# A streaming encoder layer on eight cores: q kept by 32 tokens within each head, row maxima ahead of low parts, the last roots spread once, the MLP norm taken out of the square

## The chip, the cores and the metric

One Trainium2 chip, all 8 cores. Each core runs the same program on its own 256 prompt tokens and 4 sample tokens, with no exchange between cores. The metric is the device time of the slowest core in microseconds. The kernel before takes 339.33 us, the median of three runs (338.92 to 339.47).

## The reference, cut to what matters

```python
h = x + ((sigmoid(gp) * pool(xp) + sigmoid(ga) * (attn(q, k, v) @ w_attn_up)) @ w_out)
h = h + square(relu(rmsnorm(h) @ w_up)) @ w_down
y = rmsnorm_final(h)
# xp, q, k, v, gp, ga = split(rmsnorm(x) @ w_in)
# rmsnorm(x) = x * rsqrt(mean(x*x) + 1e-6) * g      (mean over the 1024 features of a token)
# attn: 8 query heads, 2 key/value heads of 64, a learned sink per head, partial rotary,
#       a frame reads its own chunk of 64 and the chunk before
```

D_MODEL is 1024, the MLP's inner width 4096, and everything is float32. A factor that belongs to a token alone commutes with a product over features, and relu(r*z)^2 = r^2 * relu(z)^2 for positive r. Both facts are used by the kernel, the second one by the change.

## The kernel before, in words

Features lie on the 128 partitions and tokens in the free dimension (260 columns per core, 352 with the halo and all sample tokens). Float32 precision is made from three products of rounded operands: every weight tile and every activation is split into a high part (ScalarE, a copy with rounding) and a low part (VectorE, the difference), and `tile_passes` (L360 to L362) issues high by high, high by low and low by high.

The weights come as 106 units of 128x1024 (list `UNITS`): four q units, k, v, gate gp 0, four pool inputs xp, gates gp 1 to 7 (units 11 to 17), gates ga 0 to 4 (units 18 to 22), then the attention up-projection (ao), out, 32 up units and 8 times 4 down units. A unit is 24 matmuls. SyncE loads the units into seven buffers (`load_unit`, L328); ScalarE splits five ahead (`split_high`, L556), VectorE four ahead (`split_low`, L743). Each engine walks the same list in its own `step(u)`, and everything else is hung at a unit's number: `SCORES_AT`, `PROBS_AT`, `VALUES_AT`, `POOLED_AT`, `ROTATE_AT`. The order within one engine is the program's order, so a wait holds up everything written behind it on that engine. Products are summed in four PSUM banks in turn.

Attention runs between the units 12 and 22. For each of four chunks and the sample tokens (c = 4): `scores(c)` on TensorE (L469, for the sample L463 and L464), `row_max(c)` on VectorE (L802 to L805), `exps(c)` on ScalarE (L616, L618), `norm_probs(c)` on VectorE (L810 to L813), `transpose_probs(c)` on TensorE (L486, L482), `copy_probs(c)` on ScalarE, `mix_values(c)` on TensorE (L500, L497), then `attn_high(c)` on ScalarE and `attn_low(c)` on VectorE. Scores of a chunk wait for the exponentials of the chunk before, values for the low part of the chunk before. q is rotated by VectorE (`rotate`, L784) into `qbuf[P, N, NJ]`, token by token with the four heads innermost, so each rotation writes every fourth element. GpSimd multiplies the rotation's angles (L967, L969) and then does the pooling windows.

The MLP norm: TensorE sums squares over partitions into every row (`sum_squares`, L436) behind unit up 1, ScalarE takes the root (L581), VectorE the reciprocal (L773), and each up tile is `max(z, 0) * r` in one VectorE instruction (L875), squared by ScalarE (L676, L677). Down tiles are added to the residual by VectorE (L880).

The end: the last down tile is added in two column halves. ScalarE squares each (L591), TensorE sums them with the tokens on partitions (L541), ScalarE takes the roots (L593), VectorE inverts them (L930), and TensorE spreads them over all partitions twice (L549): once for VectorE, which scales six tiles from PSUM (L936, L939), and once for ScalarE, which copies them to SBUF (`rms_f`) for GpSimd, which scales two tiles (L1000). SyncE issues the stores of VectorE's tiles (L352), ScalarE the store of GpSimd's (L725).

A table of ScalarE's functions is loaded automatically ahead of the first function that is not in the one loaded. The trace has three such loads: for Sqrt at L701 (the front), for Tanh at L659 (the gates) and for Sqrt at L581 (the MLP root).

## Time and profile before

| what | value |
|---|---|
| runs, median (lowest to highest) | 339.33 us (338.92 to 339.47) |
| the profiled execution | 337.8 us, span of its slowest core 336.1 us |
| spans of the cores | 335.4 (core 5) to 336.1 us (core 3); core 0 335.9, core 1 335.6, core 6 335.7 |
| mean granted TensorE clock | 0.961 to 0.969 |
| TensorE busy | 325.9 us, 97% |
| VectorE, ScalarE, GpSimd busy | 220.8, 176.2, 45.4 us |
| chain that ended last | PE 78%, DVE 8%, issue 6%, ACT 4%, DMA 2% |

The span runs from the first to the last instruction of a core; the rest of an execution's time lies around it. PE stands for TensorE, DVE for VectorE, ACT for ScalarE, POOL for GpSimd, SP for SyncE. Matmuls overlap in the array, so busy time overstates them, and the distance from one start to the next is the better measure. An ACTq or SPq row is the issue of a DMA.

### The profile page before, as it was taken

The numbers are of one execution on the slowest core, as the hardware profiler recorded it, in microseconds if no ns is written. First come the engines' busy times: TensorE is split into PE (matmuls) and PEld (weight loads), VectorE is DVE, ScalarE is ACT, GpSimd is POOL, SyncE is SP. The second block draws the span as 40 slices with busy tenths as digits, with TensorE's granted clock in tenths as the row PEclk, the third lists the DMA queues.
The fourth block names the chain that finished last, engine by engine and source line by source line (L and its number), as shares of the span: only waits on it lengthen the run. The fifth ranks groups of instructions, "written<-read, shape, count | busy, mean of one in ns | idle before, by whom it ended". The sixth has DMA issues, their size and how long they took to land.

```text
span 336.1 us, 6386 instructions; the slowest of 8 cores (335.4 to 336.1 us)
## 1 busy us (share of the span) xinstructions
PE 325.9 (97%) x2611; PEld 320.9 (95%) x2611; DVE 220.8 (66%) x340; ACT 176.2 (52%) x319; POOL 45.4 (14%) x63
## 2 busy tenths in 40 slices
PE   8999999999999999999999999999999999999983
PEld 8899999898999999999999999999999999999983
DVE  1795999988578979758666666777445444444302
ACT  4784835676545657567555555555344344434100
POOL 0000699994200000000000000000000000000001
PEclk9988999999999998899899999999999999999995
DMA  7999766433357667638645555565555655530004
GB/s 173 299 337 311 203 192 209 136 101 103 105 185 200 224 197 213 180 117 238 202 149 177 188 182 185 187 189 189 187 189 180 194 176 179 162 112 2 0 0 129
DMA packets 19229, 57.84 MB, mean 172 GB/s; under 512 B 2944, under 2 KB 4960, under 8 KB 19200
## 3 DMA queue, kind: packets, MB, share of 16 engines
q1 hardware_dynamic: 17568, 56.19, 53.9%
q10 hardware_dynamic: 1632, 1.24, 1.4%
q8 instruction: 21, 0.34, 0.4%
q14 instruction: 8, 0.07, 0.1%
HBM read 56.13 MB, written 1.39 MB: 171 GB/s over the span
## 4 chain that ended last, share of the span: by engine, by line
PE 78%; DVE 8%; issue 6%; ACT 4%; DMA 2%; ACTq 1%; POOLq 0%; SPq 0%
PE prod L360 23%; PE prod L361 23%; PE prod L362 23%; DVE wsplit L743 3%; DMA head_raw<-head 2%; DVE qbuf L784 1%; ACT pr L616 1%; ACT wsplit L556 1%; PE prod L380 1%; PE prod L385 1%; PE prod L388 1%; PE rest L380 1%; PE rest L385 1%; PE rest L388 1%; DVE pr L813 1%
## 5 line engine op out<-in xcount | busy, mean ns | idle before, releaser
L556 ACT ACTIVATE wsplit<-raw 128x1024 fp32r<-128x1024 f32 (+1 forms) x100 | 102.9, 1033 | 90.0 <-PE prod L362 89.1
L743 DVE TENSOR_TENSOR wsplit<-raw,wsplit 128x1024 fp32r<-128x1024 f32 (+1 forms) x100 | 121.0, 1211 | 29.8 <-PE prod L362 29.8
L360 PE MATMUL prod<-nH,wsplit 128*128 128x260 f32 (+1 forms) x408 | 118.1, 290 | 0.0
L361 PE MATMUL prod<-nL,wsplit 128*128 128x260 f32 (+1 forms) x408 | 116.5, 286 | 0.0
L362 PE MATMUL prod<-nH,wsplit 128*128 128x260 f32 (+1 forms) x408 | 115.9, 284 | 0.0
L360 PEld LDWEIGHTS prod<-nH,wsplit 128*128 128x128 f32 x408 | 77.8, 191 | 0.7
L362 PEld LDWEIGHTS prod<-nH,wsplit 128*128 128x128 f32 x408 | 78.0, 191 | 0.0
L361 PEld LDWEIGHTS prod<-nL,wsplit 128*128 128x128 f32 x408 | 77.9, 191 | 0.0
L360 PE MATMUL prod<-hidH,wsplit 128*128 128x260 f32 x256 | 72.4, 283 | 0.0
L362 PE MATMUL prod<-hidH,wsplit 128*128 128x260 f32 x256 | 72.4, 283 | 0.0
L361 PE MATMUL prod<-hidL,wsplit 128*128 128x260 f32 x256 | 72.1, 282 | 0.0
L360 PEld LDWEIGHTS prod<-hidH,wsplit 128*128 128x128 f32 x256 | 48.2, 188 | 0.0
L362 PEld LDWEIGHTS prod<-hidH,wsplit 128*128 128x128 f32 x256 | 48.1, 188 | 0.0
L361 PEld LDWEIGHTS prod<-hidL,wsplit 128*128 128x128 f32 x256 | 48.1, 188 | 0.0
L1000 POOL TENSOR_TENSOR hT<-hT,rms_f 128x520 f32<-128x520 f32 x1 | 1.3, 1280 | 242.9 <-ACT rms_f L556 242.9
L875 DVE SCALAR_TENSOR_TENSOR relu<-prod,rms_h 128x260 f32<-128x260 f32 x32 | 13.7, 428 | 18.6 <-PE prod L362 18.6
L362 PE MATMUL prod<-midH,wsplit 128*128 128x260 f32 x64 | 18.7, 293 | 0.0
L360 PE MATMUL prod<-midH,wsplit 128*128 128x260 f32 x64 | 18.7, 293 | 0.0
L361 PE MATMUL prod<-midL,wsplit 128*128 128x260 f32 x64 | 18.7, 292 | 0.0
L743 DVE TENSOR_TENSOR hidL<-relu,hidH 128x260 fp32r<-128x260 f32 x32 | 13.7, 429 | 7.4 <-ACT relu L677 7.4
L880 DVE TENSOR_TENSOR hT<-hT,prod 128x260 f32<-128x260 f32 (+2 forms) x9 | 3.5, 394 | 21.9 <-PE prod L362 21.9
L576 ACT ACTIVATE sq<-hT 128x260 f32<-128x260 f32 x15 | 6.2, 413 | 15.7 <-DVE hT L880 15.7
(146 smaller groups left out, 413.5 us busy)
## 6 DMA issues: line engine op xcount, KB each, us to landing
raw<-weights SPq DMA_DIRECT2D x92, 512.0 KB, 3.8
head_raw<-head SPq DMA_DIRECT2D x7, 384.0 KB, 12.3
raw<-weights SPq DMA_DIRECT2D x8, 320.0 KB, 2.8
xT<-x ACTq DMA_DIRECT2D x4, 176.0 KB, 8.8
xT<-x SPq DMA_DIRECT2D x4, 176.0 KB, 12.5
y<-hT SPq DMA_DIRECT2D x2, 260.0 KB, 3.2
head_raw<-head SPq DMA_DIRECT2D x2, 192.0 KB, 4.4
rope<-tables SPq DMA_DIRECT2D x1, 352.0 KB, 15.2
```

The lines of the kernel that those rows point to most:

```text
L360: nc.tensor.matmul(out, wh, high, start=first, stop=False)
L361: nc.tensor.matmul(out, wh, low, start=False, stop=False)
L362: return nc.tensor.matmul(out, wl, high, start=False, stop=last)
L380: nc.tensor.matmul(bank(*PRODUCTS[u]), weight(u, 0), nH[:, k, columns(u)], start=first, stop=False)
L385: nc.tensor.matmul(bank(*PRODUCTS[u]), weight(u, 1), nH[:, k, columns(u)], start=False, stop=False)
L388: ins = nc.tensor.matmul(bank(*PRODUCTS[u]), weight(u, 0), nL[:, k, columns(u)], start=False, stop=last)
L556: return nc.scalar.activation(out, in_, ACT.Copy, scale=scale)
L576: nc.scalar.activation(sq[:, k, :], hT[:, k, :], ACT.Square).then_inc(s_sq.sem, 1)
L616: nc.scalar.activation(pr[0:rows, c % 2, i * w:(i + 1) * w], score[0:rows, i * KV // n, at:at + w], ACT.Exp, bias=negm[0:rows, i:i + 1], s ...
L743: return tt(out, x, f(high), ALU.subtract)
L875: stt(out=relu[:, m % 2, :], in0=bank(kind, m), scalar=0.0, in1=rms_h[:, :], op0=ALU.max, op1=ALU.mult).then_inc(s_relu.sem, 1)
L880: tt(hT[:, m, cols], hT[:, m, cols], bank(kind, m)[:, cols], ALU.add).then_inc(s_down.sem, 1)
```

## The change

Seven edits are made together.

1. `qbuf` is laid out in blocks of 32 tokens, and within a block head by head. Rotations write runs of 32; score rows are now head-major within a block of 32 tokens, and the sinks, the attention's high and low parts follow (`heads_apart`, `mixed_rows`). The sample's four tokens are added by one more instruction.
2. The turning of chunk 0's probabilities moves from unit 14 to 15, its values from 15 to 16.
3. On VectorE, row maxima come ahead of the low parts of the attention output.
4. The MLP's up tiles are `max(z, 0)` alone; the sum of squares is turned into 1/(mean + eps) by VectorE after unit up 3 with no root (`INVERT_H_AT`), and each down tile is multiplied by it before the residual add.
5. The low part of unit up 4's weights is made in its ordinary place, since VectorE no longer waits for a root there.
6. The last roots are spread once, not twice, and the copy for GpSimd is gone. All five pieces of y are scaled by VectorE; SyncE issues three stores and ScalarE two.
7. TensorE runs 8 products whose result is never read ahead of the last sums, and 4 ahead of the spreading (`keep_awake`).

```diff
-PROBS_AT = [14, 16, 18, 19, 20]
-VALUES_AT = [15, 17, 19, 20, 21]
+PROBS_AT = [15, 16, 18, 19, 20]
+VALUES_AT = [16, 17, 19, 20, 21]
+INVERT_H_AT = 3
-SCALED = [(0, 2, "vector"), (2, 4, "vector"), (5, 7, "gpsimd"), (4, 5, "vector"), (7, 8, "vector")]
+SCALED = [(0, 1), (1, 3), (3, 5), (5, 7), (7, 8)]
+KEEP_AWAKE = [8, 4]
+BLOCK = P // NJ
...
-        qbuf = own("qbuf", [P, N, NJ])
+        qbuf = own("qbuf", [P, NJ * N])
+        q_blocks = qbuf[:, 0:NJ * MAIN].rearrange("p (b j n) -> p b j n", j=NJ, n=BLOCK)
+        q_sample = qbuf[:, NJ * MAIN:].rearrange("p (j n) -> p j n", j=NJ)
...
+            def keep_awake(gap):
+                u = len(UNITS) - 1
+                for _ in range(KEEP_AWAKE[gap]):
+                    nc.tensor.matmul(prod[0][:, 0:N], split_of(u, 0)[:, 0:P], hidH[:, 0, :], start=True, stop=True)
...
+            keep_awake(0)
             for i in range(len(GROUPS_AT)):
                 if i < len(HALVES):
                     pe.wait_ge(*s_sq.at("last", i))
...
+            keep_awake(1)
             pe.wait_ge(*s_ftinv.at())
-            for wide in (rms_wide, rms_wide_again):
...
-                act.wait_ge(*s_wide.at(1))
-                copy(rms_f[:, :], rms_wide_again).then_inc(s_wide_copied.sem, 1)
...
-                if (kind, m) == ("up", 0):
-                    root("h")
...
+            def invert_mean_square_h():
+                dve.wait_ge(*s_sum.at("h"))
+                link(nc.vector.tensor_scalar(inv_h[:, :], squares_sum[:, 0:N], 1.0 / D, EPS, op0=ALU.mult, op1=ALU.add))
+                nc.vector.reciprocal(inv_h[:, :], inv_h[:, :]).then_inc(s_inv_h.sem, 1)
...
-                tt(kT[:, :] if i == NJ else qbuf[:, :, i], q, pair, ALU.add).then_inc(s_rot.sem, 1)
+                tt(q_blocks[:, :, i, :], by_block(q), by_block(pair), ALU.add).then_inc(s_rot.sem, 1)
+                if i == NJ - 1:
+                    tt(q_sample, qk_raw[:, 0:NJ, MAIN:N], partner[:, 0:NJ, MAIN:N], ALU.add)
...
-                if (kind, m) == ("up", 0):
-                    split_low(u + LOW_AHEAD)
-                    invert("h")
-                    dve.wait_ge(*s_r.at("h"))
...
-                    stt(out=relu[:, m % 2, :], in0=bank(kind, m), scalar=0.0, in1=rms_h[:, :], op0=ALU.max,
-                        op1=ALU.mult).then_inc(s_relu.sem, 1)
+                    nc.vector.tensor_scalar(relu[:, m % 2, :], bank(kind, m), 0.0, None, ALU.max).then_inc(s_relu.sem, 1)
...
                     for cols in parts:
-                        tt(hT[:, m, cols], hT[:, m, cols], bank(kind, m)[:, cols], ALU.add).then_inc(s_down.sem, 1)
+                        link(tt(relu[:, m % 2, cols], bank(kind, m)[:, cols], inv_h[:, cols], ALU.mult))
+                        tt(hT[:, m, cols], hT[:, m, cols], relu[:, m % 2, cols], ALU.add).then_inc(s_down.sem, 1)
...
                 for c in range(CHUNKS + 1):
+                    if u == SCORES_AT[c]:
+                        row_max(c)
+                for c in range(CHUNKS + 1):
                     if u == VALUES_AT[c]:
                         attn_low(c)
-                    if u == SCORES_AT[c]:
-                        row_max(c)
...
-            pool.wait_ge(*s_wide_copied.at())
```

## Rows read from the trace of the kernel before

**Rows 1.** Stages of core 3: us, then each engine's busy time, clock, DMA

```profile
52.00:92.00 40.00, 38.71 (x326) 35.15 (x327) 33.58 (x61) 26.43 (x81) 28.14 (x42) 1.00 0.42 124
145.00:241.00 96.00, 96.00 (x789) 96.00 (x788) 66.08 (x98) 55.44 (x98) 0.00 (x0) 0.97 0.57 182
241.00:325.60 84.60, 84.57 (x708) 84.35 (x706) 36.27 (x39) 31.69 (x39) 0.00 (x0) 1.00 0.40 125
```

**Rows 2.** Products alone in two equal stretches: busy (x count), granted clock, DMA

```profile
125.60:140.70 15.10, 15.10 (x115) 0.81 0.74 226
171.00:186.10 15.10, 15.10 (x129) 1.00 0.56 176
```

**Rows 3.** Timeline of TensorE around two late instructions: start, us, instruction, [idle before]

```profile
58.30 0.28 PE L362 MATMUL prod<-nH,wsplit 128*128 128x260 f32 x1
59.23 0.66 PE L486 MATMUL rest<-cst,pr 128*128 128x128 f32 x4 [0.65 <-DVE pr L813]
59.82 0.72 PE L469 MATMUL rest<-kT,qbuf 64*128 64x128 f32 x8
...
75.55 0.60 PE L486 MATMUL rest<-cst,pr 128*128 128x128 f32 x4
76.69 0.24 PE L463 MATMUL rest<-kT,qbuf 64*16 64x32 f32 x4 [0.55 <-ACT columns L618]
```

**Rows 4.** Timeline of VectorE in the attention stage

```profile
42.31 2.14 DVE L784 TENSOR_TENSOR qbuf<-qk_raw,partner 128x260 f32<-128x260 f32 x2
50.03 0.51 DVE L784 TENSOR_TENSOR kT<-qk_raw,partner 128x352 f32<-128x352 f32 x1
57.63 0.27 DVE L810 TENSOR_TENSOR columns<-columns 128x4 f32<-128x4 f32 x1 [0.24 <-ACT columns L618]
60.79 0.68 DVE L803 TENSOR_REDUCE columns<-rest 128x4 f32<-128x512 f32 x1
61.50 0.70 DVE L804 SCALAR_TENSOR_TENSOR columns<-columns,nsink 128x4 f32<-128x4 f32 x1
73.36 0.63 DVE L743 TENSOR_TENSOR attL<-rest,attH 128x256 fp32r<-128x256 f32 x1 [1.00 <-ACT attH L556]
```

**Rows 5.** Timeline of ScalarE in the same stage

```profile
54.15 0.35 ACTq L606 DMA_DIRECT2D k_new<-kT  x1
56.00 0.37 ACT L616 ACTIVATE pr<-rest,columns 128x128 f32<-128x128 f32 x1 [1.49 <-DVE columns L805]
62.44 0.37 ACT L616 ACTIVATE pr<-rest,columns 128x128 f32<-128x128 f32 x1 [0.62 <-DVE columns L805]
```

**Rows 6.** Groups by form: count, busy us, mean ns, idle before

```profile
L773 DVE RECIPROCAL rms_h<-rms_h 128x260 f32<-128x260 f32 x1 | 1.8, 1778 | 2.8 <-ACT rms_h L581 2.8
```

**Rows 7.** Timeline of TensorE at the end

```profile
326.47 0.83 PE L541 MATMUL rest<-ones,sq 128*128 128x1 f32 x6 [0.90 <-ACT sq L591]
```

**Rows 8.** Timelines of the other engines at the end, core 3

```profile
325.70 0.49 DVE L880 TENSOR_TENSOR hT<-hT,prod 128x128 f32<-128x128 f32 x2 [10.37 <-PE prod L362]
327.34 0.26 ACT L593 ACTIVATE rms_t<-rest,eps 128x3 f32<-128x3 f32 x1 [0.72 <-PE rest L541]
329.34 1.64 DVE L936 TENSOR_TENSOR hT<-hT,rest 128x520 f32<-128x520 f32 x3 [1.53 <-PE rest L549]
331.09 1.28 POOL L1000 TENSOR_TENSOR hT<-hT,rms_f 128x520 f32<-128x520 f32 x1 [242.89 <-ACT rms_f L556]
332.40 0.34 ACTq L725 DMA_DIRECT2D y<-hT  x1
```

**Rows 9.** The same VectorE group on core 5

```profile
328.20 1.64 DVE L936 TENSOR_TENSOR hT<-hT,rest 128x520 f32<-128x520 f32 x3 [0.92 <-PE rest L549]
```

**Rows 10.** Timeline of ScalarE at the MLP root

```profile
143.03 1.28 ACT L581 ACT_TABLE_LOAD   x1
145.18 0.48 ACT L581 ACTIVATE rms_h<-rest,eps 128x260 f32<-128x260 f32 x1 [0.87 <-PE rest L436]
```

More of the change, by code:

```diff
@@ L292, in build @@
         s_ft, s_ftroot, s_ftinv = (Signal(f"token_{n}", [()]) for n in ("squares_summed", "roots_taken", "roots_inverted"))
-        s_wide, s_wide_copied = Signal("roots_widened", [(0,), (1,)]), Signal("wide_roots_copied", [()])
-        s_y = {eng: Signal(f"y_normed_{eng}", [(i,) for i, scaled in enumerate(SCALED) if scaled[-1] == eng]) for eng in ("vector", "gpsimd")}
+        s_wide, s_y = Signal("roots_widened", [()]), Signal("y_normed", [(i,) for i in range(len(SCALED))])
         def bank_read(p):
@@ L466, in scores @@
                     for pair in range(2):
-                        at = c * CH + pair * (P // NJ)
-                        q = tokens_of(rows, at, at + P // NJ)
+                        at = (2 * c + pair) * P
+                        q = qbuf[rows, at:at + P]
                         ins = nc.tensor.matmul(score[:, g, pair * P:(pair + 1) * P], q,
@@ L715, in _ @@
                 qk_copy(i)
-            root("x")
+            root_x()
             qk_copy(NJ)
@@ L721, in _ @@
                 step(u)
[L722 to L724 removed]
+            for i, (lo, hi) in enumerate(SCALED):
+                if i % 2 == 1:
+                    act.wait_ge(*s_y.at(i))
                     act.dma_start(y[:, lo:hi, :], hT[:, lo:hi, :]).then_inc(y_out, 16)
@@ L1079 @@
     rows = np.arange(P)
-    sink_cols = [s[g, rows % NJ] for g in range(KV) for pair in range(2)]
-    sink_cols += [s[g, rows % NJ] for g in range(KV)]
+    sink_cols = [s[g, rows // (P // NJ)] for g in range(KV) for pair in range(2)]
+    sink_cols += [s[g, rows // OWN % NJ] for g in range(KV)]
     vectors = np.concatenate([by_tile(a(norm_mix)[0]), by_tile(a(pool_scale)[0]), by_tile(a(norm_mlp)[0]),
```

90 lines of the change are left out of this document (45 added, 45 removed).

## The prediction

> **What bounds the kernel now.** I read the cores first (clocks and spans are alike, 335.4 to 336.1 us), then the busy time by stage, then the timeline of TensorE wherever a stage has idle time in it, then what released each late instruction, and last the final 11 us of every engine. By stage [rows 1], TensorE is busy all 96.00 us of the MLP up phase and 84.57 of 84.60 us of the down phase. Only the stage of attention has a gap, 38.71 busy of 40.00, and the end beyond 325.6 us has no products left. So work saved on VectorE or ScalarE is worth nothing unless it removes one of the few stalls of TensorE before 325.6 us or shortens the dependent chain after it. Products of 260 columns start 15.10/129 = 0.117 us apart at the full granted clock [rows 2].
>
> The stalls, one by one [rows 3]. After unit 14 the last product starts at 58.30 and the turning of the probabilities at 59.23: 0.93 apart, of which 0.12 is issue, so 0.81 us of stall, released by the normed probabilities of VectorE. After unit 18 the turning starts at 75.55 and the sample's scores at 76.69, 1.14 later; the same pair lies 59.82 - 59.23 = 0.59 apart where nothing waits, so 0.55 us of stall, released by the exponentials of ScalarE. Together 1.36 us. The idle time of the stage, 1.29 us, leaves under 0.1 for all others [rows 1, 3].
>
> **Part by part.** (a) *q by 32 tokens within each head.* Before, each of the four rotations writes q at a stride of four: 2.14 us for two [rows 4]; the key's rotation writes 352 columns in one run and takes 0.51. I take 0.35 for a q rotation now, since it writes runs of 32, bounds 0.35 (the key's, scaled to 256) and 1.07 (no gain). VectorE gets back 4 x 0.7 less one short extra add of the sample's 16 columns, about 2.6 us. It is over 5 us behind TensorE there (rotations due after unit 7, whose products end near 36 us, run at 42.31), so the lag falls and nothing on TensorE moves directly. The copies and low parts of the attention output (VectorE 0.63 us for 256 columns in [rows 4]) also write runs; each may lose 0.2 us, off the path. Score and value products keep their shapes: nothing.
>
> (b) *Turning of the first probabilities one unit later, values of chunk 0 likewise, row maxima ahead of low parts.* The 0.81 us goes for certain: the turning now has a whole unit (24 x 0.12 = 2.8 us) more. What is late next is the scores of chunk 2, which wait for the exponentials of chunk 1 and now come 0.81 plus the moved value products earlier. I add the chain up. ScalarE's four store issues begin at 54.15 and the exponentials of chunk 0 at 56.00, 1.85 later [rows 5]; VectorE starts their norming at 57.63 [rows 4], so a group of exponentials takes 1.6. The store issues follow a gate that VectorE gives about 1 us earlier, so they begin at 53.1 and the exponentials run from 54.95 to 56.55. From the end of the exponentials to the maxima of chunk 1 VectorE takes 60.79 - 57.60 = 3.2 (norming, a low part of weights, a gate), so 59.75. The maxima end where ScalarE starts on them, 62.44 - 60.79 = 1.65 (1.1 if the four-element instruction of 0.70 us at 61.50 takes 0.2): 60.85 to 61.4. Exponentials 1.6: 62.45 to 63.0. TensorE: the chunk 1 scores now follow unit 14 at 58.42 and take 0.65, unit 15 starts at 59.05 and issues for 24 x 0.12 = 2.9, the turning takes 0.6: it arrives at 62.6. A new stall of 0 to 0.4, taken as 0.1. The second stall: maxima of chunk 3 were behind a low part that waited 1.00 us for ScalarE and took 0.63 [rows 4]; ahead of it they come some 1.3 us sooner, more than the 0.55 needed. The low part that is now later is needed only a unit later. So stalls fall by 1.36, the small rest of 0.1 may go, 0.1 comes back: 1.4 us gained; bounds 0.6 and 1.5.
>
> (c) *MLP norm factored out of the square.* The root and the reciprocal (1.78 us, [rows 6]) leave the front of unit up 0 and a reciprocal with one more pass comes after unit up 3. TensorE was fully busy there all the same, so nothing is gained; VectorE idles 30 of 96 us in that phase [rows 1], and four banks of products separate it from TensorE, so the 2.2 us block costs nothing either. If that cover were gone it would be 2.2 - 4 x 1.0 < 0 still. Seven full-width multiplies of about 0.4 us in the down phase lie in VectorE's 48 idle of 84.6 us. The eighth is on the path. Two adds of half the columns took 0.49 us together [rows 8]; now each half is a multiply, a wait for it, and an add. With 0.29 each, 0.04 for each wait and 0.08 of overlap between the halves: 1.14. That is +0.65 us, bounds +0.4 (the add between two tiles in SBUF shorter) and +0.9.
>
> (d) *The table of Sqrt.* This is an edit that the diff does not spell out. Before, ScalarE loads a table at 143.03 us for the MLP root, 1.28 us long [rows 10], and the last root finds it there: no load follows. With that root gone, the last table in use is that of the exponentials, and the load falls between the last square and the last root. The load at 143.03 began while its Sqrt still waited (that ran only after the sum of squares, at 145.18), so I let it begin when the last square ends. The root starts today 0.72 us after that [rows 8]: the load ends 1.28 + 0.02 after it, so +0.58, taken as +0.6. Bounds: 0 (placed under other work) and +1.28 (begun only after the sums).
> The Trainium skill, page "ScalarE: Activation LUTs", section "What ACT_TABLE_LOAD costs", gives 1.28 us too but adds a drain of 1.38 us to every switch; by that rule this term would be about +2.0. No row here shows the drain: after the load at 143.03 the root waited for its sums anyway.
>
> (e) *Roots spread once, dummies around.* The spreading runs at the full clock on core 5 and at half on core 3: from the reciprocal's end to VectorE's first scaling 0.92 against 1.53 us [rows 8, 9]; four of the eight cores are as core 3. Eight dummies are 0.94 us, in a gap that shows 0.90 idle today [rows 7] and now is longer by (c), so they delay nothing; four more are 0.47 us in the wait for root and reciprocal, which (d) makes longer. If they hold the clock, the cold cores gain 0.61 and the warm ones nothing. The waits grow, so this is not sure; bounds 0 and 0.61. The second spreading was read by the copy for GpSimd alone.
>
> (f) *All scaling on VectorE, five stores alternating between two queues.* Today GpSimd scales until 332.37 and ScalarE issues the last store at 332.40, 3.06 after VectorE's first scaling at 329.34 [rows 8]. Five on VectorE: 0.33 + 3 x 0.61 + 0.48 = 2.64 (two-tile steps start 0.61 apart, a one-tile step 0.33), issue at 2.78. Gain 0.28, bounds 0 and 0.5: the last store is now half as large and the first comes earlier, but landing took 3.7 us to the end of the span on core 3 and 4.7 on core 5, whose scaling began 1.1 us earlier, so part of the landing is a shared limit.
>
> Tail of core 3: +0.65 +0.6 -0.61 -0.28 = +0.36. A core that was warm: +0.65 +0.6 -0.28 = +0.97, from a span of 335.7 (core 6), that is 336.7, +0.6 on the slowest of today. I take +0.5 for the slowest core. **Sum:** -1.4 + 0.5 = -0.9 us. Profiled span 336.1 becomes 335.2 and the profiled 337.8 becomes 336.9; the runs' median 339.33, 1.5 above that execution, becomes 338.4.
>
> **Rivals.** *A: the stall moves to the scores of chunk 2 in full.* For: the chain in (b) ends within 0.4 us of TensorE's arrival, and one more instruction of 0.70 instead of 0.2 makes it 0.9. Against: it needs two such on one chain. Gain 0.6, time 339.2. Chance 0.13. *B: the tail does not grow*, because the load is placed early or the pair of half steps pipelines: -1.4 - 0.2, 337.7. Against: both earlier loads stand directly before the function that needs them. Chance 0.12. *C: the slower side, the load of the table begins only when the sums are there, and the longer wait costs the clock.* Place: between the last square and the spreading. Price: 0.65 + 1.28 - 0.28 = +1.65 on core 3, and +1.65 + 0.61 = +2.26 on a core that was warm, from 335.7 to 338.0, +1.9 on the slowest of today. With the 1.4 of the stalls that is +0.5: 339.8. It decides from a tail of +1.4 on; slower by over 0.2% needs +2.1. For: TensorE idles over 1 us before the spreading, and half of the cores fell already with less. Against: the load at 143.03 did not wait. With only one of the two parts it ends at 338.8 to 339.2. Chance 0.17, of which slower by over 0.2% a third. *D: one more stretch at the 0.81 clock.* The tile's products went 115 against 129 in 15.1 us [rows 2], so one stretch costs 15.1 x 14/129 = 1.6 us; there are three now, each about 15 us long, and dense products are where they stand. Then -0.9 + 1.6: 340.0. Against: 171 to 325 us is as dense and has none. Chance 0.08.
> The Trainium skill, page "TensorE: Matmul & The Clock Gate", Part 1, has a current limiter at 13/16 of the clock once three cores of a die run dense products. The three stretches at 0.81 agree, the 150 us without one do not.
>
> **How the numbers follow.** The forecast has 0.50, own range 337.8 to 339.1. A measurement of this kernel tells a change from none at about 0.2%, 0.7 us: faster is below 338.65, slower above 340.0. Faster: 0.38 of the main case and all of B, 0.50. Slower: a third of C, half of D, and 0.02 unnamed, 0.12. The rest, 0.38, within. Range 337.4 to 339.9.
>
> **What would show it.** Right: no idle before the turning near 59 us and before the sample's scores near 76; rotations of q near 0.35 us; TensorE as full in the up phase as before; an ACT_TABLE_LOAD of 1.28 us at the end just before the last root, and that root 1.1 to 1.4 us later behind the last product; spreading within 0.9 us on most cores; no GpSimd at the end. Wrong: a new wait at the scores of chunk 2 over 0.4 us; no load at the end; half clock during the spreading; another stretch of 0.81; a last store that lands no earlier for all that.

## The result, and the profile after

The change makes the kernel slower: 339.79 us (median of 11 runs) against 338.58 us of the kernel before, timed in turn with it (11 runs), ratio 1.004 with a 95% interval of 1.0025 to 1.0054. That is +1.2 us where -0.9 was forecast; the median lies near the upper end of the forecast range (337.4 to 339.9), but the change went the other way. Executions in which the cores of a die ran some per cent longer at a lower clock are left out of every ratio. The profiled execution took 339.5 us (before 337.8), its slowest core spans 337.7 us.

The first view is three cores of the changed kernel: span and mean granted clock of TensorE.

```profile
core 2: 336.7 us, clock 0.970
core 3: 337.7 us, clock 0.970
core 4: 335.4 us, clock 0.973
```

The mean clock is higher than before (0.961 to 0.969), and still the cores are longer on average (336.7 against 335.8 us); only core 4 is shorter. TensorE at 0.81 of its clock is seen in two stretches of about 15 us now (on the second die the later one is broken by some 5 us at full clock), three before, and one stretch costs 1.6 us [rows 2]. So the change lost more than the times say: a stretch less hides part of it.

The stages of core 3, as [rows 1]. The attention stage starts 1.40 us later, as the first scores do (53.30 against 51.90); the last stage has 0.4 us more for the later end (us; busy time of TensorE, its weight loads, VectorE, ScalarE, GpSimd; clock, DMA share, GB/s):

```profile
53.40:93.40 40.00, 39.19 (x329) 35.76 (x330) 32.62 (x59) 26.02 (x82) 27.32 (x42) 1.00 0.47 127
145.00:241.00 96.00, 96.00 (x795) 95.94 (x793) 66.05 (x98) 54.31 (x95) 0.00 (x0) 1.00 0.63 183
241.00:326.00 85.00, 85.00 (x714) 85.00 (x713) 39.30 (x46) 31.68 (x39) 0.00 (x0) 1.00 0.43 125
```

Stages hide small changes. So I cut every core's execution at the same events and compare the distances. The table holds means over the eight cores, in us:

| from, to | before | after |
|---|---|---|
| first scores to last values (attention) | 36.18 | 35.73 |
| last values to the MLP's sum of squares | 56.62 | 56.74 |
| that sum to the last product | 180.62 | 180.04 |
| last product to the end of the last square | 1.34 | 1.92 |
| last square to the start of the root | 0.72 | 1.31 |
| start of the root to the first scaling | 1.70 | 1.53 |
| first scaling to first issue, to last issue | 0.72 + 2.03 | 0.45 + 2.21 |
| last issue to the last landing | 3.83 | 4.52 |

Three things stand out: attention gained 0.45 where 1.4 was forecast; the two steps of norm and root grew as forecast; and the landing, forecast unchanged, is 0.7 longer. The third row is shorter only because a stretch at 0.81 is missing (1.6); without that it would be about 1.0 longer.

*Attention, TensorE.* Its timeline on core 3 answers [rows 3]:

```profile
59.74 0.28 PE L380 MATMUL prod<-nH,wsplit 128*128 128x260 f32 x1
59.96 0.72 PE L489 MATMUL rest<-kT,qbuf 64*128 64x128 f32 x8
...
63.62 0.60 PE L506 MATMUL rest<-cst,pr 128*128 128x128 f32 x4
65.02 0.72 PE L489 MATMUL rest<-kT,qbuf 64*128 64x128 f32 x8 [0.81 <-ACT columns L635]
...
77.05 0.60 PE L506 MATMUL rest<-cst,pr 128*128 128x128 f32 x4
77.58 0.24 PE L483 MATMUL rest<-kT,qbuf 64*16 64x32 f32 x4
```

Both old stalls are gone: nothing waits before the turning at 63.62, and the sample's scores follow the turning at 77.05 by 0.53. But the scores of chunk 2 at 65.02 start 1.40 behind a turning instead of 0.53, released by ScalarE's exponentials: a new stall of 0.87 us (0.7 to 1.05 on the other cores).

*What they wait for.* VectorE's timeline, the chain up to the maxima of chunk 1, and ScalarE's exponentials behind it:

```profile
59.09 1.03 DVE L835 TENSOR_TENSOR pr<-pr,columns 128x512 f32<-128x512 f32 x1
60.04 1.43 DVE L755 TENSOR_TENSOR wsplit<-raw,wsplit 128x1024 fp32r<-128x1024 f32 x1
61.40 0.42 DVE L880 TENSOR_TENSOR gate_p<-prod,rms_x 128x260 f32<-128x260 f32 x1
61.74 0.68 DVE L825 TENSOR_REDUCE columns<-rest 128x4 f32<-128x512 f32 x1
62.45 0.69 DVE L826 SCALAR_TENSOR_TENSOR columns<-columns,nsink 128x4 f32<-128x4 f32 x1
...
55.09 0.35 ACTq L623 DMA_DIRECT2D k_new<-kT  x1
63.37 0.37 ACT L633 ACTIVATE pr<-rest,columns 128x128 f32<-128x128 f32 x1 [1.10 <-DVE columns L827]
```

VectorE has no idle time anywhere in this chain: it is simply late, with a weight's low part of 1.43 us ahead of the maxima. First scores lie at 53.30 on this core (51.90 before), so the exponentials of chunk 1 start 10.07 behind them against 10.54 before: 0.47 sooner, where 1.0 to 1.6 was expected.

*Rotations of q.* VectorE and GpSimd side by side, where [rows 4] had 2.14 for two and 0.51 for the key:

```profile
43.44 1.85 DVE L804 TENSOR_TENSOR qbuf<-qk_raw,partner 128x256 f32<-128x256 f32 x2
46.91 0.96 DVE L804 TENSOR_TENSOR qbuf<-qk_raw,partner 128x256 f32<-128x256 f32 x1
49.69 1.17 DVE L804 TENSOR_TENSOR qbuf<-qk_raw,partner 128x256 f32<-128x256 f32 x1
50.78 0.16 DVE L806 TENSOR_TENSOR qbuf<-qk_raw,partner 128x16 f32<-128x16 f32 x1
50.86 0.52 DVE L801 TENSOR_TENSOR kT<-qk_raw,partner 128x352 f32<-128x352 f32 x1
...
45.87 1.72 POOL L989 TENSOR_TENSOR qk_raw<-qk_raw,rope 128x260 f32<-128x260 f32 x1
48.64 1.93 POOL L989 TENSOR_TENSOR qk_raw<-qk_raw,rope 128x352 f32<-128x352 f32 x1
```

Every rotation of q lies beside one of GpSimd's multiplies and takes 0.93 to 1.17 us, 1.02 on average. That of the key, with more columns, begins when GpSimd's last multiply has ended (48.64 + 1.93 = 50.57) and takes 0.52.

*The end of core 3*, as [rows 6 to 8]:

```profile
326.06 0.29 DVE L896 TENSOR_TENSOR relu<-prod,inv_h 128x128 f32<-128x128 f32 x1 [9.90 <-PE prod L380]
326.38 0.29 DVE L897 TENSOR_TENSOR hT<-hT,relu 128x128 f32<-128x128 f32 x1
326.79 0.77 ACT L611 ACTIVATE sq<-hT 128x128 f32<-128x128 f32 x2 [11.19 <-DVE hT L897]
327.57 1.28 ACT L613 ACT_TABLE_LOAD   x1
328.87 0.26 ACT L613 ACTIVATE rms_t<-rest,eps 128x3 f32<-128x3 f32 x1
330.26 2.24 DVE L956 TENSOR_TENSOR hT<-hT,rest 128x260 f32<-128x260 f32 x4 [0.92 <-PE rest L570]
```

The load of the table starts when the squares end and the root follows it at once. The stores have landed 4.3 us after the last issue; before it took 3.2 on this core.

### The profile page after: what moved, and what is told of

Its sections match the earlier page's. It is cut to its first block, busy times and chain, and to the rows that moved or that the text cites. A ratio compares the mean times of both kernels' runs of the same rounds, so it can differ in the third digit from the quotient of the medians.

```text
span 337.7 us, 6406 instructions; the slowest of 8 cores (335.4 to 337.7 us)
## 1 busy us (share of the span) xinstructions
PE 325.5 (96%) x2617; PEld 320.7 (95%) x2617; DVE 224.4 (66%) x352; ACT 174.5 (52%) x317; POOL 43.6 (13%) x62
## 3 DMA queue, kind: packets, MB, share of 16 engines
HBM read 56.13 MB, written 1.39 MB: 170 GB/s over the span
## 4 chain that ended last, share of the span: by engine, by line
PE 84%; DVE 8%; ACT 3%; DMA 2%; issue 1%; ACTq 1%; SPq 0%; DVEq 0%
PE prod L378 25%; PE prod L380 25%; PE prod L379 25%; DVE wsplit L755 3%; DMA head_raw<-head 2%; PE prod L398 1%; PE prod L406 1%; PE prod L403 1%; DVE qbuf L804 1%; ACT pr L633 1%; PE rest L406 1%; PE rest L403 1%; PE rest L398 1%; PE rest L520 1%; ACT wsplit L577 1%
## 5 line engine op out<-in xcount | busy, mean ns | idle before, releaser
L890 DVE TENSOR_SCALAR relu<-prod 128x260 f32<-128x260 f32 x32 | 13.7, 427 | 20.4 <-PE prod L380 20.3
L896 DVE TENSOR_TENSOR relu<-prod,inv_h 128x260 f32<-128x260 f32 (+2 forms) x9 | 3.6, 398 | 21.4 <-PE prod L380 21.4
L755 DVE TENSOR_TENSOR head_split<-head_raw,head_split 128x768 fp32r<-128x768 f32 (+1 forms) x9 | 7.8, 868 | 9.1 <-ACT head_split L577 9.1
```

The source lines that it names most:

```text
L755: return tt(out, x, f(high), ALU.subtract)
L890: nc.vector.tensor_scalar(relu[:, m % 2, :], bank(kind, m), 0.0, None, ALU.max).then_inc(s_relu.sem, 1)
L896: link(tt(relu[:, m % 2, cols], bank(kind, m)[:, cols], inv_h[:, cols], ALU.mult))
```

## The experiments

The further runs took place on the chips numbered 0, 4, 6 and 10; of the first measurement the chip's number is not on record. Each ratio compares two kernels on one chip, but runs that are set beside each other can come from different ones (e3_tail from chip 0, e14_oddlate, e15_nodum and e16_even from chip 6). The kernel before takes 333.4 to 333.8 us on each of them, and no profile from them shows a stretch of TensorE at 0.81, so their distances compare cleanly. The table gives each run's ratio to the kernel before and the distances of the table above (means over the cores): "to sum" runs from the last values, "squares" from the last product to the end of the last square, "root" from there to the start of the root, "landing" from the last issue to the last landing. Of the kernel before there are only times from these chips, no profile; runs that leave a part as it was stand for it.

| run | ratio [95%] | attention | to sum | to last product | squares | root | landing |
|---|---|---|---|---|---|---|---|
| e1_sqrt | 1.0061 [1.0046, 1.0076] | 35.83 | 55.07 | 180.04 | 1.92 | 0.70 | 5.36 |
| e2_att | 0.9990 [0.9976, 1.0005] | 35.83 | 54.95 | 179.24 | 1.34 | 0.72 | 3.74 |
| e3_tail | 1.0039 [1.0026, 1.0053] | 36.18 | 54.96 | 179.24 | 1.34 | 0.72 | 5.13 |
| e4_norm | 1.0051 [1.0031, 1.0070] | 36.20 | 54.96 | 179.24 | 1.92 | 1.31 | 3.56 |
| e5_oneq | 1.0092 [1.0075, 1.0109] | 35.86 | 55.07 | 180.04 | 1.92 | 1.31 | 4.75 |
| e11_pad | 1.0063 [1.0048, 1.0077] | 35.83 | 54.96 | 179.24 | 1.92 | 1.31 | 4.92 |
| e12_defer | 0.9959 [0.9946, 0.9972] | 35.05 | 54.95 | 179.24 | 1.34 | 0.72 | 4.03 |
| e13_shift | 1.0031 [1.0020, 1.0041] | 36.10 | 55.13 | 180.04 | 1.33 | 0.72 | 3.72 |
| e6_twoq | 0.9995 [0.9986, 1.0004] | 36.17 | 54.96 | 179.24 | 1.34 | 0.72 | 3.68 |
| e14_oddlate | 1.0008 [0.9996, 1.0020] | 36.20 | 54.95 | 179.24 | 1.34 | 0.72 | 3.76 |
| e15_nodum | 1.0033 [1.0019, 1.0046] | 36.20 | 54.95 | 179.24 | 1.34 | 0.72 | 5.30 |
| e16_even | 0.9977 [0.9966, 0.9988] | 36.20 | 54.95 | 179.24 | 1.34 | 0.72 | 3.28 |
| e8_quietb | one execution | 35.76 | 54.95 | 179.24 | 1.34 | 0.72 | 4.16 |
| e9_quieta | one execution | 34.81 | 55.07 | 180.04 | 1.92 | 1.31 | 5.07 |
| e19_order | 0.9999 [0.9989, 1.0008] | 36.12 | 54.96 | 179.24 | 1.34 | 0.72 | 4.00 |
| e17_best | 0.9938 [0.9924, 0.9951] | 35.03 | 54.95 | 179.24 | 1.34 | 0.72 | 2.97 |
| e18_mended | 0.9977 [0.9964, 0.9991] | 35.03 | 54.96 | 179.24 | 1.92 | 1.31 | 3.20 |

**The parts alone.** The change falls into attention (edits 1 to 3), the norm (4 and 5) and the end (6 and 7). Each was put into the kernel before by itself.

e2_att, attention alone:

```diff
+PROBS_AT = [15, 16, 18, 19, 20]
+VALUES_AT = [16, 17, 19, 20, 21]
...
+                tt(q_blocks[:, :, i, :], by_block(q), by_block(pair), ALU.add).then_inc(s_rot.sem, 1)
...
                 for c in range(CHUNKS + 1):
+                    if u == SCORES_AT[c]:
+                        row_max(c)
+                for c in range(CHUNKS + 1):
                     if u == VALUES_AT[c]:
                         attn_low(c)
-                    if u == SCORES_AT[c]:
-                        row_max(c)
```

> The kernel before with the attention edits alone (q by 32 tokens, first probabilities one unit later, row maxima ahead). The traces of before and after put the stage from the first scores to the last values at 36.2 and 35.7 us, so if the edits act alone this is 0.4 to 0.5 us faster than before (ratio 0.9985), with a new wait of 0.9 us at the scores of chunk 2. My prediction had 1.4 us (0.996). Rival: the MLP and tail edits have no part in this stage, but the lighter front of unit up 0 would show in the step from the last values to the sum of squares: 56.62 before, 56.74 after, no difference.

Measured: ratio 0.9990, -0.3 us, attention 35.83. The part that was to bring 1.4 brings 0.35; the rest went into the new stall. From the turning to the scores of chunk 2 it is 1.74 us on core 3, where 0.53 lie between them without a wait:

```profile
60.12 0.60 PE L497 MATMUL rest<-cst,pr 128*128 128x128 f32 x4
61.86 0.72 PE L480 MATMUL rest<-kT,qbuf 64*128 64x128 f32 x8 [1.14 <-ACT columns L629]
```

e4_norm, the factored norm alone (the tile `rms_f` stays, so nothing moves in memory):

```diff
...
+                    nc.vector.tensor_scalar(relu[:, m % 2, :], bank(kind, m), 0.0, None, ALU.max).then_inc(s_relu.sem, 1)
...
+                        link(tt(relu[:, m % 2, cols], bank(kind, m)[:, cols], inv_h[:, cols], ALU.mult))
+                        tt(hT[:, m, cols], hT[:, m, cols], relu[:, m % 2, cols], ALU.add).then_inc(s_down.sem, 1)
...
```

> The kernel before with the factored MLP norm alone. Last product to last square 1.92 us instead of 1.34, last square to root 1.31 instead of 0.72: +1.2 us, no gain anywhere else (ratio 1.0035). Rival: products start earlier in the up phase without the root in front, and part comes back, +0.8 us or less; or the stores land faster when issued later, +0.6.

Measured: ratio 1.0051, +1.7 us. Up and down phase cost nothing (54.96 and 179.24, as in runs without it). Squares +0.58, root +0.59, and from root to first scaling it is 2.0 us on six cores and 1.4 on two, 1.85 on average, against 1.39 to 1.55 in the runs without the norm's edits: the longer wait lost six cores the clock in the spreading. That part of rival C is real where no dummies run; in the changed kernel they run.

e1_sqrt, the changed kernel with the table of Sqrt loaded before the last down product ends:

```diff
+                if u == UNIT["down", KD - 1, 0]:
+                    nc.scalar.activation(warm[:, 1:2], eps, ACT.Sqrt)
```

> The changed kernel with one more ScalarE instruction: a Sqrt of one column when the first quarter of the last down tile is done, so that the table of Sqrt is loaded there, beside products. If the load before the last root costs what the trace shows (root 1.31 us after the last square against 0.72 before), this one is 0.6 us faster than the changed kernel, about +0.6 us against the kernel before (ratio 1.002), with the root about 0.7 us behind the last square. Rival: the end is set by the stores, which all cores share; then the root comes earlier and the end does not move by more than 0.2 us.

Measured: square to root 0.70 instead of 1.31, so in the distances the load was worth 0.6 us and nothing beyond. The ratio is still 1.0061: most of the loss lies elsewhere.

e3_tail, the end alone (roots spread once, all scaling on VectorE, dummies, five pieces from the tiles 0, 1, 3, 5 and 7):

```diff
+SCALED = [(0, 1), (1, 3), (3, 5), (5, 7), (7, 8)]
+KEEP_AWAKE = [8, 4]
...
```

> The kernel before with the tail edits alone (roots spread once, dummies, five scalings on VectorE, stores from two queues in turn), no factored norm. From last square to root 0.72 us as before; root to first scaling 1.4 us or 2.0 us by the clock; first scaling to last store issue 2.67. If two queues slow the stores, the landing of the last one takes 4.5 us instead of 3.8 and the kernel is +0.5 us slower than before (ratio 1.0015). Rival: the slower landing comes from the cores being later or closer together for another reason; then this one is 0.2 to 0.3 us faster than before.

Measured: ratio 1.0039, +1.3 us. Everything up to the issues is as before or shorter; the landing takes 5.13 us. Runs that keep the old end (e2, e4, e12, e13, e19) have 3.56 to 4.03, 3.8 on average.

**The landing.** Three things in it are new: two queues used in turn, the dummies, and where the pieces begin.

e5_oneq, the changed kernel with all five stores on SyncE:

```diff
-                if i % 2 == 0:
+                if True:
                     sp.wait_ge(*s_y.at(i))
...
-                if i % 2 == 1:
+                if False:
                     act.wait_ge(*s_y.at(i))
```

> The changed kernel with all five stores of y issued by SyncE. Theory: two queues that carry stores at once slow the landing; then it falls from 5.1 to 5.4 us after the last issue to about 3.8, and the kernel is about 1 us faster than with two. Rival: what slows the landing is that all cores store at the same time and from one engine's pace (sizes and order of the five pieces); then it stays at 5 us and the last issue is a little later (SyncE issues are 0.5 us apart).

e6_twoq, the kernel before with its stores alternating between SyncE and ScalarE:

```diff
-                if eng == "vector":
+                if i in (0, 3):
                     sp.wait_ge(*s_y[eng].at(i))
...
+                if i in (1, 4):
+                    act.wait_ge(*s_y[eng].at(i))
+                    act.dma_start(y[:, lo:hi, :], hT[:, lo:hi, :]).then_inc(y_out, 16)
...
```

> The kernel before with two of VectorE's four stores issued by ScalarE, in turn with SyncE, pieces and their makers as before. If two queues at once slow the landing, first store issue to last landing grows from about 5.7 us to 7 (ratio 1.003). The run with one queue spoke against that already (4.75 us after the last issue, as with two), so I expect no change, 0.9995 to 1.001.

Measured: one queue still lands in 4.75 us (ratio 1.0092), two queues in the kernel before in 3.68 (0.9995). The number of queues is cleared from both sides.

e15_nodum, e3_tail without dummies:

```diff
-KEEP_AWAKE = [8, 4]
+KEEP_AWAKE = [0, 0]
```

> The tail edits alone without the twelve dummy products, changed pieces kept. The clock is at half during the spreading on some cores (2 to 4 of 8), where with dummies it is on none or one: root to first scaling 1.7 us in the mean instead of 1.4, so +0.1 to +0.6 us on the slowest core. Rival: the dummies do nothing for the time, or they slow the stores, then it is the same or faster by up to 1 us.

Measured: 1.0033 against 1.0039 of e3_tail, 5.30 us of landing against 5.13, 1.55 against 1.39 from root to first scaling. The times show neither a cost nor a gain of the dummies where the norm is not factored. They are worth something behind the factored norm: there the change takes 1.40 to 1.53 us from root to first scaling (e5_oneq, e11_pad), e4_norm without them 1.85.

e14_oddlate and e16_even, e3_tail with other pieces:

```diff
-SCALED = [(0, 1), (1, 3), (3, 5), (5, 7), (7, 8)]
+SCALED = [(0, 2), (2, 4), (4, 5), (5, 7), (7, 8)]
```

> The tail edits alone, as in the run with them, but the five pieces cut as in the kernel before: tiles 0-2, 2-4, 4-5, 5-7, 7-8. Theory of the cut: a tile of y is 1040 bytes of a partition's row in memory, so a piece that begins or ends on an odd tile does so at 16 past a multiple of 32 bytes; the changed order has such borders at 1, 3, 5 and 7, the order before at 5 and 7. If they slow the writes, first issue to last landing falls from 7.3 us to about 6.2 and the kernel is 1 us faster than with the changed pieces. Rival: it is the small first piece and the pace of the engine, or the dummy products; then the landing stays above 7.

```diff
-SCALED = [(0, 1), (1, 3), (3, 5), (5, 7), (7, 8)]
+SCALED = [(0, 2), (2, 4), (4, 6), (6, 7), (7, 8)]
```

> The same with pieces 0-2, 2-4, 4-6, 6-7, 7-8: one odd border, at 7. By the theory of the cut this lands fastest, first issue to last landing about 5.7 us or less, and the kernel is at or below the kernel before (ratio 0.998 to 1.000). By the rival it is no different from the one before it.

Measured: pairs of tiles that begin on an odd tile are three in e3_tail, one in e14_oddlate, none in e16_even, and the landing takes 5.13, 3.76 and 3.28 us; the ratios are 1.0039, 1.0008 and 0.9977. A tile is 260 x 4 = 1040 bytes, so an odd tile begins 16 bytes past a multiple of 32. The queues of core 3 from 324 to 334 us (packets, MB, share of 16 engines' time) in e3_tail:

```profile
q10 hardware_dynamic: 288, 0.53, 21.8%
q1 hardware_dynamic: 432, 0.53, 21.8%
```

and in e14_oddlate:

```profile
q1 hardware_dynamic: 432, 0.53, 15.8%
q10 hardware_dynamic: 288, 0.53, 14.1%
```

The same packets and bytes take 43.6% of the engines' 10 us in one and 29.9% in the other: the packets take longer, there are not more of them. Core 3 alone does not put the other two in order, for in e16_even it has 32.1%:

```profile
q1 hardware_dynamic: 432, 0.67, 20.5%
q10 hardware_dynamic: 288, 0.40, 11.6%
```

The mean of the eight cores does: each of the 16 engines spends 4.50 us on the packets of the stores in e3_tail, 3.48 in e14_oddlate and 3.11 in e16_even. A packet of two tiles has 2080 bytes. Piece by piece, again as a mean over the cores, the traces have:

| run, piece | first tile | ns per packet |
|---|---|---|
| e3_tail, e14_oddlate, e16_even: all pairs from an even tile | 0, 2, 4 | 87 to 92 |
| e3_tail, second piece | 1 | 88 |
| e3_tail, third piece | 3 | 145 |
| e3_tail, fourth piece | 5 | 181 |
| e14_oddlate, fourth piece | 5 | 123 |

At the same point of the end, 2.2 us after the first issue, the pair from tile 3 takes 145 ns and the one from tile 4 in e16_even 92, so it is not only that a piece comes late. But the first odd pair of e3_tail, 0.8 us earlier, is not slow at all, and the last piece (tile 7, odd in all three runs) gets slower with them, 88, 68 and 59 ns. So an odd beginning is not enough by itself: what came just before counts too, and what exactly is slow stays open. The order of the sizes differs between the runs as well, and no run changed it alone. Which side of the transfer minds the 16 bytes wasn't tried either, since source and target are shifted alike.

**The long middle.** In e1_sqrt and e5_oneq, made from the changed kernel, the way from the last values to the last product is 0.12 + 0.80 us longer than in e2_att, e3_tail and e4_norm, which together hold every edit. What those three keep and the changed kernel has lost is one tile in memory: without `rms_f` everything allocated behind it slides by 1056 bytes, the weights' tiles `raw` and `wsplit` first, so that it lies 96 bytes off in its place within 128. The MLP's up operands `nH` and `nL` lie ahead of it and stay; the down operands slide with the weights.

e11_pad, the changed kernel with an unused tile in the place of `rms_f`:

```diff
-        rms_x, inv_h = own("rms_x", [P, XC]), own("inv_h", [P, N])
+        rms_x, inv_h, spare = own("rms_x", [P, XC]), own("inv_h", [P, N]), own("spare", [P, N])
```

> The changed kernel with the 1040-byte tile that it dropped put back unused, so that every later tile lies where it lay before (the split weights start at a multiple of 128 bytes again, not 96 past one). Theory: the place of the weights sets TensorE's rate. In the run with all edits, products of the up phase start 0.1211 us apart, in the three runs with one group of edits each 0.1200, and only the first has moved tiles. Then the up and down phases together take 179.2 us instead of 180.0, and the kernel is 0.8 us faster than the run with the early root, apart from that root (ratio to before about 1.0055 where the changed kernel with the early root had 1.006 and would have 1.008 without it). Rival: the two edits of VectorE's and ScalarE's load together slow TensorE (factored norm beside the q layout); then the phases stay at 180.0.

e13_shift, the kernel before with 96 unused bytes ahead of `raw`:

```diff
+        gap = own("gap", [P, 24])
         raw = own("raw", [P, RAW, WIDTH])
```

> The kernel before with a gap of 96 bytes ahead of the raw weights, nothing else: raw and split weights start 96 bytes past a multiple of 128, as in the changed kernel. By the theory of the place, the up phase is 0.8 us longer than in the kernel before (ratio 1.0024), products there 0.1211 us apart. By the rival it is unchanged (1.000).

Measured: the unused tile takes 55.07 and 180.04 back to 54.96 and 179.24; the 96 bytes alone make the kernel before 1.0 us slower (1.0031) with 55.13 and 180.04. Both ways shown. Products on core 3 in a piece of the up phase and one of the down phase (us; busy and count, clock, DMA) in e13_shift:

```profile
200.00:230.00 30.00, 30.00 (x250) 1.00 0.64 190
260.00:290.00 30.00, 30.00 (x253) 1.00 0.62 183
```

in the changed kernel:

```profile
200.00:230.00 30.00, 30.00 (x250) 1.00 0.61 179
260.00:290.00 30.00, 30.00 (x253) 1.00 0.65 190
```

and in e11_pad:

```profile
200.00:230.00 30.00, 30.00 (x252) 1.00 0.64 189
260.00:290.00 30.00, 30.00 (x253) 1.00 0.61 178
```

TensorE is busy all 30 us in each, but shifted it starts 250 products where it otherwise starts 252 (253 in e2_att), at the same full clock: 0.1211 against 0.1200 us apart over the phase. In the down phase all are alike (0.1196). In the up phase one operand moved and the other not. The traces hold two more signs. The units ahead of the MLP that read `nH` are slower too (0.1237 against 0.1229 in e13_shift), and the out units, where both operands moved, are not (0.1197). But the attention up-projection, where both moved as well, is 0.8 ns slower in e13_shift (0.1212 against 0.1205) and unchanged in e1_sqrt. So the distance between the two operands is not the whole of it, and the cause stays open.

**The late maxima.** e12_defer is e2_att with one more edit, the low part of unit 17's weights behind the maxima of chunk 1 instead of ahead:

```diff
...
+                if u == SCORES_AT[1]:
+                    split_low(u + LOW_AHEAD - 1)
-                if u + LOW_AHEAD < len(UNITS) and u != UNIT["up", 0, 0]:
+                if u + LOW_AHEAD < len(UNITS) and u not in (UNIT["up", 0, 0], SCORES_AT[1] - 1):
```

> The kernel before with the attention edits, and with the low part of unit 17's weights (1.2 to 1.4 us of VectorE) made behind the row maxima of chunk 1, not ahead. Theory: the new wait at the scores of chunk 2 comes from VectorE's queue, so it goes (0.9 to 1.2 us to under 0.2) and the stage from first scores to last values takes 34.8 us instead of 35.8; ratio to before 0.996. Rival: ScalarE's exponentials or the later chunks become the next wait and the stage stays above 35.5.

Measured: ratio 0.9959, attention 35.05 against 35.83. TensorE's timeline has the scores 0.53 behind the turning, no stall:

```profile
60.37 0.60 PE L497 MATMUL rest<-cst,pr 128*128 128x128 f32 x4
60.90 0.72 PE L480 MATMUL rest<-kT,qbuf 64*128 64x128 f32 x8
```

So it was VectorE's chain that held the scores, and moving 1.4 us of it out of the way brings most of what was forecast.

e19_order leaves q's layout as it was and takes the order edits alone:

```diff
+PROBS_AT = [15, 16, 18, 19, 20]
+VALUES_AT = [16, 17, 19, 20, 21]
...
+                    if u == SCORES_AT[c]:
+                        row_max(c)
+                for c in range(CHUNKS + 1):
                     if u == VALUES_AT[c]:
                         attn_low(c)
-                    if u == SCORES_AT[c]:
-                        row_max(c)
```

> The kernel before with the order edits alone: chunk 0's turning and values a unit later, row maxima ahead of low parts; q stays token by token. Theory: the rotations gained only 4 x 0.2 = 0.8 us on VectorE from the layout, and the wait at the scores of chunk 2 hangs on VectorE's lag, so without the layout it is up to 0.8 us longer than with it: first scores to last values 36.2 to 36.6 us against 36.18 of the kernel before and 35.83 of the attention edits together, ratio 0.999 to 1.002. Rival: the lag is taken up before chunk 1's maxima, the layout is worth nothing, 35.8 us and 0.999.

Measured: 0.9999, attention 36.12; the stall is longer still:

```profile
60.34 0.60 PE L486 MATMUL rest<-cst,pr 128*128 128x128 f32 x4
62.41 0.72 PE L469 MATMUL rest<-kT,qbuf 64*128 64x128 f32 x8 [1.46 <-ACT columns L618]
```

The order of the work alone brings nothing; the layout's small saving on VectorE (four rotations of 1.221 us on average before, four of 1.016 and one of 0.164 after: 0.65 us) comes back as 0.3 us less of the stall, 1.14 against 1.46.

**Why a rotation takes 1 us.** In e8_quietb (from the kernel before) and e9_quieta (from the changed one) GpSimd's multiplies for q are cut to 16 columns, which leaves most of q's rotation out, and its pooling is held until the rotations are done (the other multiply is cut in the same way):

```diff
-                tt(q, q, rope[:, 0, lo:hi], ALU.mult).then_inc(s_turn.sem, 1)
+                tt(q[:, 0:16], q[:, 0:16], rope[:, 0, lo:lo + 16], ALU.mult).then_inc(s_turn.sem, 1)
...
+            pool.wait_ge(*s_rot.at(NJ))
```

> The kernel before, with GpSimd's two multiplies for each q rotation cut from 260 to 16 columns and its pooling held back until the rotations are done (so most of q is turned by no angle, and the output differs). Theory: GpSimd's instructions at the same time make the rotations of q long, 1.22 us each on average in the kernel before; alone they take 0.4 to 0.6 us even at a stride of four elements. Rival: the stride makes them long, they stay at 1.0 us or more.

> The changed kernel, with the same cut of GpSimd's work (the output differs). Theory: a rotation of q in runs of 32 takes 0.35 to 0.45 us when GpSimd is quiet, against 1.02 with it; together with the look at the kernel before this splits the 1.22 us into stride, GpSimd and bare instruction. Rival: the blocked access patterns themselves cost it, it stays near 1.0 us.

Measured, VectorE's timeline of e8_quietb and then of e9_quieta:

```profile
39.50 1.09 DVE L784 TENSOR_TENSOR qbuf<-qk_raw,partner 128x260 f32<-128x260 f32 x2
41.93 0.62 DVE L784 TENSOR_TENSOR qbuf<-qk_raw,partner 128x260 f32<-128x260 f32 x1
42.77 1.21 DVE L743 TENSOR_TENSOR wsplit<-raw,wsplit 128x1024 fp32r<-128x1024 f32 x1
```

```profile
39.76 0.75 DVE L804 TENSOR_TENSOR qbuf<-qk_raw,partner 128x256 f32<-128x256 f32 x2
41.93 0.42 DVE L804 TENSOR_TENSOR qbuf<-qk_raw,partner 128x256 f32<-128x256 f32 x1
42.64 1.21 DVE L755 TENSOR_TENSOR wsplit<-raw,wsplit 128x1024 fp32r<-128x1024 f32 x1
```

With GpSimd quiet a rotation takes 0.62 at the stride of four (260 columns) and 0.42 in runs of 32 (256 columns); with GpSimd at work 1.22 and 1.02. So the stride costs 0.2 us and GpSimd 0.6. The Trainium skill, page "GPSIMD Engine Reference", section "Specifications", says that the two engines share their interfaces to SBUF and contend when a VectorE instruction has two inputs there, as these rotations do; the two runs agree, with 0.6 us for 256 columns. Low parts of weights fall from 1.36 to 1.21 as well. In e9_quieta VectorE catches up, and attention takes 34.81 us with no stall at the scores of chunk 2: what the forecast had counted on, but only with GpSimd's work taken away. In e8_quietb attention gains too (35.76), though the order is the old one.

**Does it add up?** e17_best is the kernel before with e12_defer's edits and e16_even's; the norm stays as it was. e18_mended is the changed kernel with the deferred low part, the unused tile and the even pieces. Both have these lines:

```diff
...
-SCALED = [(0, 1), (1, 3), (3, 5), (5, 7), (7, 8)]
+SCALED = [(0, 2), (2, 4), (4, 6), (6, 7), (7, 8)]
...
+                if u == SCORES_AT[1]:
+                    split_low(u + LOW_AHEAD - 1)
...
```

> The kernel before with the attention edits, the low part of unit 17's weights behind the row maxima of chunk 1, and the edits at the end with pieces that begin on even tiles only; the MLP norm as before. Theory, the parts add up: 0.9959 x 0.9977 = 0.9936 of the kernel before, -2.1 us: first scores to last values 35.05, up phase at 0.1200 us a product, last store's issue to landing 3.3. Rival: the earlier end of one part meets a limit that the other leaves, ratio 0.995 to 0.996.

> The changed kernel with three mends: the low part of unit 17's weights behind the row maxima of chunk 1, an unused tile of 1040 bytes that puts the weights back in their place, and pieces of the store that begin on even tiles. The norm stays factored. Theory, the sum explains all: the version without the factored norm measured 0.9938, and 0.58 + 0.59 = 1.17 us come on top, ratio 0.9973 (0.996 to 0.999), that is -0.9 us, what was forecast for the change as a whole. First scores to last values 35.05, up phase 54.95, last product to last root 1.92 + 1.31, last issue to landing 3.3. Rival: something of the change is not in the sum yet, ratio 1.000 or more.

Measured: 0.9938 [0.9924, 0.9951], 2.1 us faster than before, where the product of the parts is 0.9936; and 0.9977, where the sum gave 0.9973. The factored norm is the difference of the two, 1.3 us. Nothing large is missing from the account. In us against the kernel before, for the change as it would stand on the later chips (an estimate from the distances): attention -0.3, placement +0.9, norm +0.6, table +0.6, landing +1.1 (4.92 against 3.8; 5.4 in e1_sqrt), spreading and scaling within 0.1: together +2.9. The changed kernel itself has no run there, but three are one step from it: e5_oneq +3.1, e11_pad with the placement's 0.9 added +3.0, e1_sqrt with the table's 0.6 added +2.6. On the first chip the landing grew by 0.7 only and the stretch of 0.81 that is missing returned 1.6: the table's steps sum to +0.7, the mean of the spans grew by 0.9 (335.8 to 336.7), the times by 1.2. Whether the change has a hand in that stretch is open.

## Why the prediction was wrong, step by step

*(a) q by blocks: the step that failed first.* Forecast were 0.35 us a rotation and 2.6 us back to VectorE; it was 1.02 and 0.65. The upper bound (1.07, no gain) was the right end, though it took a rotation of before at half the pair's 2.14; the four average 1.22. The price was read from the key's rotation as if the stride were the only difference (and scaling its 0.51 from 352 to 256 columns gives 0.37, not 0.35). The other difference stood in the same trace. GpSimd's last multiply ended at 49.70, just before the key's rotation at 50.03 [rows 4]:

```profile
47.77 1.93 POOL L969 TENSOR_TENSOR qk_raw<-qk_raw,rope 128x352 f32<-128x352 f32 x1
```

The lone instruction does cost 0.42, but not beside GpSimd.

*(b) The stalls: mechanism right, a term mis-sized.* The stalls of 0.81 and 0.55 went, as said. The new one, taken as 0.1 with 0.4 at most, is 0.87 on core 3 (up to 1.05 on the others, and 1.2 in e2_att), since the chain was counted from a VectorE that (a) would have moved 1 us forward; it moved 0.47. The four-element instruction took the long price too (0.69). Rival A named this very wait, with a gain of 0.6 (0.45 seen), and had a chance of 0.13: too low, since (a), on which it hung, had a bound of no gain in its own text. As measured, 1.95 us less of VectorE's time came back ahead of this chain than was counted on (0.65 of 2.6). That the low part of the weights stood in the way is shown by e12_defer, which moves it and has no stall.

*(c) The norm: right.* +0.58 against +0.65 on the path, nothing in the two phases by e4_norm.

*(d) The table of Sqrt: right, +0.59 against +0.6.* The load starts 0.01 behind the squares and the root 0.02 behind the load. The Trainium skill, page "ScalarE: Activation LUTs", section "What ACT_TABLE_LOAD costs", adds a drain of 1.38 us to a switch; by an estimate from that the term would have been about +2.0, and neither this load nor e1_sqrt's 0.6 shows it. Here the measurement decides.

*(e) Spreading: between its bounds.* Two of eight cores had half clock there instead of four, 0.17 us in the mean. Without the factored norm the dummies show in no time (e15_nodum).

*(f) Scaling and stores: failed on the landing.* From first scaling to last issue it is 2.66 us instead of 2.75 (0.28 less was forecast), but the landing was taken as unchanged and grew by 0.7 on the first chip and by 0.9 to 1.6 on the others (e5_oneq 4.75, e11_pad 4.92, e1_sqrt 5.36, against 3.8). The text called it a shared limit and counted pieces and their sizes, but never asked at which byte they begin.

*Not in the sum at all:* where `rms_f` went, the tiles behind it slid, and the way to the last product lost 0.9 us. The prediction put this at nothing without a reason. "TensorE as full in the up phase" was named as the sign that all was well; it was full, 96.00 of 96.00, and its products 0.1211 us apart instead of 0.1200. *Rival D* came with the other sign: a stretch at 0.81 less, 1.6 us back. So the sum, off by 2.1 us in the times of the first chip, is off by nearly 4 where no such stretch hides it.

## What to carry to other kernels

A busy engine is not a fast one: in a full phase compare the distance from one start to the next, and after any edit that frees or adds a tile look where the large operands begin. Before a pattern is blamed for a slow instruction, look what the neighbour engine does at that moment, and compare with the same line at a quiet one. When a tensor is stored in pieces, look at which byte each begins: here the choice of pieces was worth 2.1 us (e3_tail to e16_even, by their ratios), more than both stalls.

## What the runs showed of the hardware

- A VectorE addition of two 256-column operands in SBUF takes 0.42 us alone and 1.02 beside GpSimd's multiplies; a stride of four in its output adds 0.2 (e8_quietb, e9_quieta).
- Weights and all behind them 96 bytes further make the up phase's products 0.1211 us apart instead of 0.1200, at the full granted clock and with TensorE always busy (e13_shift, e11_pad). The down phase's stay 0.1196. Why is open.
- Stores in 2080-byte packets that begin 16 bytes past a multiple of 32 can be slower: with three such pieces, one and none of five the landing takes 5.13, 3.76 and 3.28 us and the engines 4.50, 3.48 and 3.11 us for the same bytes. A packet takes 123 to 181 ns instead of 87 to 92, except in the first such piece (88 ns).
- The number of stretches at 0.81 of the clock is not the kernel's alone: three (before) and two (after) in the profiles of the first measurement, none in the 17 profiles from the chips 0, 4, 6 and 10, where the kernel before is 5 us faster.
